# Twelve more expert slots ahead of the tail, and part of the mixed heads' masking moved from VectorE to ScalarE

**Profiler page.** One profiled execution on the slowest core, in us unless ns is written; L12 is line 12 of the kernel. 1 busy time (PEld: TensorE's weight loads), 2 busy tenths in 40 slices (PEclk: granted clock), 3 DMA queues, 4 the chain that ended last, 5 costly groups with the idle time before them and its releaser, 6 DMA issues.

```text
span 2532.6 us, 26006 instructions
## 1 busy us (share of the span) xinstructions
PE 2078.4 (82%) x8796; PEld 1567.8 (62%) x8796; DVE 1757.6 (69%) x3703; ACT 672.9 (27%) x1569; POOL 779.6 (31%) x539
## 2 busy tenths in 40 slices
PE   9999999999999999999999989997554545454454
PEld 7887788887878788777888868885111212121121
DVE  6751240002438789787787978677999999999987
ACT  2104212103442321771320235632111111111110
POOL 0000000000001244454443322135745556455551
PEclk9999999999999999999999999998767777777777
DMA  7764454443446699999999987488999999999996
GB/s 275 280 251 137 152 201 151 156 156 118 117 158 259 264 391 401 361 380 377 421 421 421 407 319 271 183 343 330 421 421 413 422 421 421 421 422 422 422 421 270
DMA packets 115924, 797.81 MB, mean 315 GB/s; under 512 B 14384, under 2 KB 17584, under 8 KB 20432
## 3 DMA queue, kind: packets, MB, share of 16 engines
q0 software_dynamic: 74448, 539.53, 52.2%
q1 hardware_dynamic: 41344, 256.62, 27.5%
HBM read 790.80 MB, written 5.29 MB: 314 GB/s over the span
## 4 chain that ended last, share of the span: by engine, by line
PE 55%; DVE 22%; DMA 12%; issue 7%; POOL 2%; ACT 2%; DVEq 0%; SPq 0%; POOLq 0%; ACTq 0%
PE PS L678 41%; DMA uv<-in_expert_uv,experts 8%; DVE uv L1714 5%; PE PS L675 4%; DMA reg<-in_expert_uv,experts 4%; DVE acc L1743 3%; DVE reg L1714 2%; PE PS L633 2%; DVE ring L1714 2%; POOL uv L606 1%; DMA uv<-x_tokens 1%; PE PS L839 1%; PE PS L843 1%; DVE reg L1655 1%; PE PS L829 1%
## 5 line engine op out<-in xcount | busy, mean ns | idle before, releaser
L678 PE MATMUL PS<-reg,ring 128*128 128x256 f32 x5984 | 1338.7, 383 | 30.5 <-ACT reg L1221 6.8
L678 PEld LDWEIGHTS PS<-reg,ring 128*128 128x128 f32 x5984 | 1134.6, 192 | 201.8 <-issue 44.4
L606 POOL DMA_INDIRECT uv<-in_expert_uv,experts x342 | 547.6, 1601 | 1593.5 <-DVE experts L1696 790.9
L633 PE MATMUL PS<-uv,spare 128*128 128x512 f32 x292 | 192.8, 818 | 236.8 <-ACT spare L1151 236.8
L1743 DVE SCALAR_TENSOR_TENSOR acc<-uv,coef,acc 128x1024 f32<-128x1024 f32 x265 | 340.5, 1285 | 9.4
L633 PEld LDWEIGHTS PS<-uv,spare 128*128 128x128 f32 x292 | 72.5, 263 | 358.4 <-issue 358.4
L1714 DVE CUSTOM_DVE_ANT_0 uv<-uv,h_tok 128x1024 f32<-128x1024 f32 x229 | 271.0, 1219 | 24.8 <-DMA uv<-in_expert_uv,experts 24.8
L1162 ACT ACTIVATE acts<-dots 128x2 f32<-128x2 f32 (+2 forms) x185 | 37.6, 203 | 746.8 <-DVE dots L1714 746.7
L633 PE MATMUL PS<-ring,spare 128*128 128x512 f32 x152 | 111.9, 900 | 90.6 <-ACT spare L1151 90.6
L2037 DVE TENSOR_TENSOR reg<-PS,reg 128x256 f32<-128x256 f32 x16 | 6.7, 422 | 204.8 <-PE PS L678 204.8
L1714 DVE CUSTOM_DVE_ANT_0 uv<-uv,reg 128x1024 f32<-128x1024 f32 x113 | 133.2, 1220 | 13.8 <-DMA uv<-in_expert_uv,experts 13.5
(11 more groups left out here) (294 smaller groups left out, 2038.3 us busy)
## 6 DMA issues: line engine op xcount, KB each, us to landing
ring<-in_weights SPq DMA_DIRECT2D x227, 1024.0 KB, 6.0
uv<-in_expert_uv,experts POOLq DMA_INDIRECT x342, 15.5
kv_half<-reg SPq DMA_DIRECT2D x1, 2052.0 KB, 11.0
reg<-kv_half SPq DMA_DIRECT2D x1, 2052.0 KB, 16.6
reg<-in_x_t SPq DMA_DIRECT2D x2, 1024.0 KB, 6.2
reg<-in_sub_t SPq DMA_DIRECT2D x2, 1024.0 KB, 4.8
reg<-in_expert_uv,experts POOLq DMA_INDIRECT x95, 24.9
toep<-rel_neg SPq DMA_DIRECT2D x11, 128.0 KB, 9.2
```

The lines of the kernel that those rows point to most:

```text
L606: gp.indirect_dma_start(UV[r], None, a["expert_uv_2"], bass.IndirectOffsetOnAxis(ap=experts[:, e % 256:e % 256 + 1], axis=0))\
L633: mm = pe.matmul(PS[:, 6 + j, :], diag[:, n % 4, :], UV[BUF[s]][:, D + 512 * j:D + 512 * j + 512], start=begins, stop=ends, **LAX)
L678: mm = pe.matmul(out_tile(n, t), w[:, t * P:(t + 1) * P], mv, start=first and k == order[0], stop=last and k == order[-1])
```

**Timings so far.**

| what | before |
|---|---|
| time, median of 3 runs | 2536.72 us (2535.89 to 2537.2) |
| the profiled execution's own time | 2534.45 us |
| its span in the profile | 2532.6 us |
| PE busy | 2078.4 us (82%) |
| DVE busy | 1757.6 us (69%) |
| ACT busy | 672.9 us (27%) |
| POOL busy | 779.6 us (31%) |
| HBM read | 790.80 MB |

**Task.**

```python
# stick-breaking heads
z = einsum('bhtd,bhsd->bhts', q, k) * scale
visible = s < t
log_keep = where(visible, log_sigmoid(-z), 0.0)
log_between = cumsum(log_keep, reverse=True) - log_keep
w = where(visible, exp(log_sigmoid(z) + log_between), 0.0)
out = einsum('bhts,bhsd->bhtd', w, v)
# experts: 128 slots (8 heads x 16) for each token
u = take(expert_u, ib, axis=0)
act = gelu(einsum('td,tkd->tk', xb, u))
vv = take(expert_v, ib, axis=0)
y = einsum('tk,tkd->td', gb * act, vv)
```

**Patch.** Six more half steps are called ahead of the tail, which are twelve slots: one behind each of mixed heads 1 and 5 (MORE_MIXED), one more behind the last block of OM, which stands ahead of WO2, and three in the query stage (MORE_QUERY). FOUR grows by eight slots, to slot 195, and FIRST_PE and WIDE move by twelve. In the mixed heads of the second half, the 512 logit columns that lie wholly in the past, of the 896 in all, need no mask: ScalarE now scales them out of PSUM (`far_logits`), and VectorE masks the other 384. In the same way the two mLSTM weight tiles of the past get bias and exponential from ScalarE in one instruction each, straight from PSUM; VectorE no longer adds their bias. Some semaphores are merged to make room for two new ones; that part of the diff is left out.

```diff
@@ -116,7 +116,7 @@
 
 
 NS = 4 * NSLOT
-FOUR = ((152, 188),)
+FOUR = ((152, 196),)
 IN_FOURS = set(itertools.chain(*(range(a, b) for a, b in FOUR)))
 GROUPS = [(s, s + (4 if s in IN_FOURS else 2)) for s in range(0, 2 * NSLOT, 2) if s not in IN_FOURS or s % 4 == 0] + [(s, s + 4) for s in range(2 * NSLOT, NS - 4, 4)] \
     + [(NS - 4, NS - 2), (NS - 2, NS - 1), (NS - 1, NS)]
@@ -125,7 +125,7 @@
 GROUP_OF = [g for g, (s0, s1) in enumerate(GROUPS) for _ in range(s0, s1)]
 
 
-FIRST_PE = 206
+FIRST_PE = 218
 
 
 def on_pe(s):
...
-NUV0, NUV1, WIDE = 7, 16, 212
+NUV0, NUV1, WIDE = 7, 16, 224
 CHANGE = ENTRIES.index(WIDE)
...
 MORE = (2, 6, 10, 14, 18)
-TICKS = [int(hf == 1 and (kind, i) not in NO_STEP) for hf, kind, i in SEQ]
+MORE_MIXED = (1, 5)
+MORE_QUERY = (2, 6, 10)
+TICKS = [int(hf == 1 and (kind, i) not in NO_STEP) + (1 if (hf, kind, i) == (1, OM, 1) else 0) for hf, kind, i in SEQ]
 _ends = list(itertools.accumulate(1 + apart for apart in APART))
-STEPS = _ends.index(sum(TICKS) + 4 + len(MORE)) + 1
+STEPS = _ends.index(sum(TICKS) + 4 + len(MORE) + len(MORE_MIXED) + len(MORE_QUERY)) + 1
 assert GROUPS[STEPS][0] <= FIRST_PE and STEPS < GROUP_OF[15 * TOPK]
...
+        ml_far, z_far = sem("ml_far"), sem("z_far")
...
                     if c:
                         pe.wait_ge(z_in, base + c)
+                        if hf:
+                            pe.wait_ge(z_far, c)
                     if c >= 3 and c % 2:
                         pe.wait_ge(ml_p, mb + c // 2)
                     for kt in range(nkt):
@@ -873,6 +877,8 @@
 
                 def ml_scores(e):
                     pe.wait_ge(z_in, base + min(2 * e + 3, NH2))
+                    if hf:
+                        pe.wait_ge(z_far, min(2 * e + 3, NH2))
                     if e:
                         pe.wait_ge(ml_p, mb + e)
                     else:
@@ -946,14 +952,16 @@
                     if c % 2 == 0:
                         ml_scores(c // 2)
                     else:
-                        pe.wait_ge(ml_arg, 8 * hf + nkt * (c // 2 + 1))
+                        pe.wait_ge(ml_arg, 8 * hf + 2 * (c // 2 + 1))
+                        if hf:
+                            pe.wait_ge(ml_far, 2 * (c // 2 + 1))
                     next(fill)
                     if c == NH2 - 1:
                         ml_values(NML - 1)
                     values(c)
                     if c % 2 and c < NH2 - 1:
                         ml_values(c // 2)
-                    if hf and c % 2 == 0:
+                    if hf and (c % 2 == 0 or c in MORE_MIXED):
                         next(experts_pe)
                 assert next(fill, None) is None
...
@@ -1113,6 +1121,8 @@
                         if t == 0:
                             for _ in range(TICKS[n - 1]):
                                 next(experts_pe)
+                        if hf and m - 2 in MORE_QUERY:
+                            next(experts_pe)
...
+                def far_logits(c):
+                    act.wait_ge(z_mm, base + c + 1)
+                    if c >= 2:
+                        act.wait_ge(sb_exp, base + c - 1)
+                    act.activation(zb[c % 2][:, 0:2 * T], PSF[:, 0:2 * T], ACT.Copy, scale=HD2 ** -0.5).then_inc(z_far, 1)
+
                 def soft(c):
                     a_ = ab[c % 3]
+                    if hf:
+                        far_logits(c)
                     act.wait_ge(z_in, base + c + 1)
                     if base + c >= 3:
                         act.wait_ge(y_mm, base + c - 2 if c >= 3 else base)
+                    if hf:
+                        act.wait_ge(z_far, c + 1)
                     act.activation(a_, zb[c % 2], ACT.Abs).then_inc(sb_ln, 1)
                     act.wait_ge(sb_ln, 3 * (base + c) + 1)
                     act.activation(a_, a_, ACT.Exp, scale=-1.0).then_inc(sb_ln, 1)
@@ -1468,8 +1488,13 @@
                         .then_inc(evac_sem(n, t), 1)
 
                 def ml_exps(e):
-                    act.wait_ge(ml_arg, 8 * hf + nkt * (e + 1))
-                    act.activation(wts[:, 0:ncausal(hf)], wts[:, 0:ncausal(hf)], ACT.Exp).then_inc(ml_exp, 1)
+                    act.wait_ge(ml_arg, 8 * hf + 2 * (e + 1))
+                    if hf:
+                        for kt in range(2):
+                            act.activation(wts[:, T * kt:T * kt + T], PS[:, 7, 0:T], ACT.Exp, bias=b_cols[:, kt, e:e + 1])\
+                                .then_inc(ml_far, 1)
+                    near = slice(2 * T * hf, ncausal(hf))
+                    act.activation(wts[:, near], wts[:, near], ACT.Exp).then_inc(ml_exp, 1)
...
                     settle()
+                    if hf and c in MORE_MIXED:
+                        owe(1)
...
@@ -2147,7 +2176,9 @@
                     dve.wait_ge(z_mm, base + c + 1)
                     if c >= 2:
                         dve.wait_ge(sb_exp, base + c - 1)
-                    dve.scalar_tensor_tensor(zb[c % 2], PSF[:, 0:ncol], HD2 ** -0.5, neg, ALU.mult, ALU.add).then_inc(z_in, 1)
+                    near = slice(2 * T * hf, ncol)
+                    dve.scalar_tensor_tensor(zb[c % 2][:, near], PSF[:, near], HD2 ** -0.5, neg[:, near], ALU.mult, ALU.add)\
+                        .then_inc(z_in, 1)
 
                 def softplus(c):
                     dve.wait_ge(sb_ln, 3 * (base + c) + 3)
@@ -2159,11 +2190,10 @@
                         dve.wait_ge(ml_mm, mb + e)
                     else:
                         dve.wait_ge(b_copy, 2 * hf + 1)
-                    for kt in range(nkt):
+                    for kt in range(2 * hf, nkt):
                         at_, qs = causal(hf, kt)
-                        mask = neg[:, at_] if kt < 2 * hf else after[:, 0:at_.stop - at_.start]
-                        dve.scalar_tensor_tensor(wts[:, at_], PS[:, 7, qs], b_cols[:, kt, e:e + 1], mask,
-                                                 ALU.add, ALU.add).then_inc(ml_arg, 1)
+                        dve.scalar_tensor_tensor(wts[:, at_], PS[:, 7, qs], b_cols[:, kt, e:e + 1],
+                                                 after[:, 0:at_.stop - at_.start], ALU.add, ALU.add).then_inc(ml_arg, 1)
...
                     if c % 2 and c < NH2 - 1:
                         tick(hf, VM if c < 4 else OM, c // 2 % 2)
+                        if hf and c in MORE_MIXED:
+                            next(experts_dve)
                     if c % 2 == 0:
                         if hf:
                             next(experts_dve)
@@ -2269,6 +2301,8 @@
                             top_list(0, 16 * tt + m, TT * m + tt)
                     if m % 2 == 0:
                         tick(hf, PQ, m // 2)
+                    if hf and m - 1 in MORE_QUERY:
+                        next(experts_dve)
```

More of the change, by code:

```diff
@@ L385, in build @@
         corner = sem("corner")
-        rel_loaded, rel_turned, rel_stored, q_turned = (sem(n) for n in (
-            "rel_loaded", "rel_turned", "rel_stored", "q_turned"))
+        rel_loaded, turned, rel_stored = (sem(n) for n in ("rel_loaded", "turned", "rel_stored"))
         s_mm, s_max, s_exp, s_rinv, s_norm, p_xpose, p_copy, pv_mm, y_done = (sem(n) for n in (
@@ L411, in build @@
         stored_last = sem("stored_last")
-        gate2_out, gate2_in = sem("gate2_out"), sem("gate2_in")
+        gate2_row = sem("gate2_row")
         uv_in = [sem(f"uv_in{r}") for r in range(NUV1)]
@@ L498, in _ @@
                 if (hf, kind, i) == (0, V1, 0):
-                    sp.wait_ge(rel_turned, 1)
+                    sp.wait_ge(turned, 1)
                     sp.dma_start(rel_neg, REL).then_inc(rel_stored, 16)
@@ L533, in _ @@
                     sp.wait_ge(mod_done, 2)
-                    sp.dma_start(bass.AP(gate2_dram.tensor, 0, [[1, P], [P, KT]]), mod[:, 40:48], allow_slow_non_contiguous=True).then_inc(gate2_out, 16)
+                    sp.dma_start(bass.AP(gate2_dram.tensor, 0, [[1, P], [P, KT]]), mod[:, 40:48], allow_slow_non_contiguous=True).then_inc(gate2_row, 16)
                 if (hf, kind, i) == (0, WO2, 0):
-                    sp.wait_ge(gate2_out, 16)
-                    sp.dma_start(gate2[:, :], bass.AP(gate2_dram.tensor, 0, [[0, P], [1, D]])).then_inc(gate2_in, 16)
+                    sp.wait_ge(gate2_row, 16)
+                    sp.dma_start(gate2[:, :], bass.AP(gate2_dram.tensor, 0, [[0, P], [1, D]])).then_inc(gate2_row, 16)
                 if (kind, i) == (PQ, 0):
@@ L1751, in finish @@
                 if t == 0:
-                    dve.wait_ge(gate2_in, 16)
+                    dve.wait_ge(gate2_row, 32)
                 if shared:
@@ L1951, in half @@
                     dve.wait_ge(rel_loaded, 16)
-                    dve.tensor_scalar(REL, REL, -1.0, None, ALU.mult).then_inc(rel_turned, 1)
-                    dve.tensor_scalar(q_gain[:, :], col("q_g"), -HD1 ** -0.5, None, ALU.mult).then_inc(q_turned, 1)
-                    dve.wait_ge(q_turned, 1)
+                    dve.tensor_scalar(REL, REL, -1.0, None, ALU.mult).then_inc(turned, 1)
```

(2 more changed lines are left out.)

**Outcome.** The kernel needs nearly the same time, 0.38% more.

The changed kernel takes 2546.31 us (median of 7 runs, 2544.3 to 2547.73), the kernel before 2536.72 us: a ratio of 1.0038, 95% interval 1.0029 to 1.0047. It is slower by 9.6 us where 10 us less was forecast.

What follows compares the result with a forecast made beforehand. The prediction took the tail to be bound by gather transfers, with DMA engines full at 421 GB/s. It summed -30 (tail) + 3 (mixed heads) + 11 (WO2) + 6 (query stage) = -10 us, 2527 us, range 2513 to 2540 us.

Steps and rivals of the forecast that it cites:

- The tail, 30 us for twelve slots: In the tail, bound by gather transfers at 421 GB/s: twelve slots fewer at 2.49 us each take 30 us off.
- WO2, 11 us: In WO2, whose end waits for VectorE: about 13.5 us more work, less 2.5 us idle time, so 11 us longer.
- The query stage, 6 us: In the query stage: 6 us longer, as ScalarE's queue can delay query tiles and fewer gathers are ready for the tail.
- The mixed heads, 3 us: In the mixed heads: 3 us longer; VectorE gets about 10 us more and 8 us less, half steps back to back.
- The way to a slower kernel that the prediction named: Ahead of the tail: 7 buffers cannot refill, VectorE waits for gathers, stages grow 36 us or more, 2543 us; slower 0.16.

**Why the prediction was wrong.**

The time moved to the other side: 2527 us was forecast, 2546.3 us was measured, and the range ended at 2540. Of the four terms of the sum three held.

- **The tail, 30 us for twelve slots: right.** It lost 29.3 us (789.72 to 760.45), at an unchanged 421 GB/s.
- **WO2, 11 us: right.** It grew by 12.1 us (28.07 to 40.17), for the reason given: VectorE sets its end (TensorE waited 5.3 us for its last sums), and got 12.9 us more to do there (22.89 to 35.81), with the routing step among it. Two small errors offset each other: 13.5 us of work were forecast, and VectorE's idle time was to shrink by 2.5 us and shrank by 0.8.
- **The query stage, 6 us: right.** It grew from 66.26 to 72.39 us, and one of the reasons given is in the trace: ScalarE, waiting for dots, held up the query tiles, and TensorE waited 4.5 us for its copies, where it had not waited for them before.
- **The mixed heads, 3 us: this step failed.** They grew by 19.4 us (120.60 to 139.97). The step weighed VectorE's work, about 10 us added and 8 us taken away, and that was right: its busy time there rose by 2.7 us. It left out the engine between a half step of dots and the next one of accumulation. The GELU is ScalarE's, and the kernel lets ScalarE owe it until the end of the next head. Behind head 1 the new half step is one of dots, and the accumulation follows early in head 2 on VectorE, ahead of that head's mLSTM product; ScalarE reached the GELU only after all its own work of head 2. VectorE stood for 10.86 us, TensorE behind it for 7.05 us. It is TensorE that sets the pace of the heads: before the change it was busy for 115.82 of their 120.60 us, so that a stand of it lengthens them whatever VectorE's sum of work is.

**The main cause of the slowdown is that wait.** With the GELU moved to right behind the exponential of head 2, and nothing else changed, the wait vanished, the heads got 9.9 us shorter, and the kernel took 2536.2 us, as much as before the change (ratio 1.0002, 0.9992 to 1.0012). All other stages stayed within 0.4 us. So the wait is worth the whole loss of 9.6 us, and about half of the 19 us between the forecast and the measured time. Of the 9.9 us, 7.1 us are TensorE no longer standing and 2.8 us its shorter busy time for the same matmuls (122.44 to 119.61): behind the stand its granted clock had been 0.50, 1.2 in place of 2.4 GHz. The Trainium skill, page "PSUM — Partial Sum Buffer", section "Engine vs sequencer instructions", says that the queues of ScalarE and VectorE are strict FIFO; the trace agrees, as the GELU, whose dots had been ready since 1576.3 us, began only at 1590.5, behind a wait of 5.0 us for a tile that it does not need.

**Why the change would not have paid without that wait either.** The tail's 29 us were given back where VectorE, or the order in which engines wait for one another, set the pace: 12 us in WO2, 6 us in the query stage, and still 9.5 us over the kernel before in the heads. By the busy times of TensorE those 9.5 us are 5.7 us of standing and 3.8 us of slower matmuls. The trace of the kernel with the early GELU has a stand of 5.7 us behind head 5: VectorE waits 3.6 us for a second late GELU there, and then has the accumulation of 5.25 us to do ahead of what TensorE waits for. That this is the cause is read from the trace; no run took it away. With the two half steps behind heads 1 and 5 left out the kernel took 2541.3 us: eight slots in WO2 and the query stage cost 23.7 us there and brought 19.5 us. Only the query stage had room: with the masking and its three half steps alone the kernel took 2529.2 us (ratio 0.9973, 0.9962 to 0.9984). These two kernels differ by the one half step of two slots ahead of WO2. Against the kernel before, timed with each, the first took 5.1 us more and the second 5.7 us less, so this half step cost some 11 us net, about as much as the wait behind head 1; the forecast had seen its cost and booked it against all twelve slots together.

**The way to a slower kernel that the prediction named** was that 7 buffers could not refill and that VectorE would wait for gathers. In the changed kernel it did not happen: one dot product waited 0.26 us for its gather. The size that it gave, 36 us or more of growth ahead of the tail, came true (37.6 us), but by another way: VectorE waited for ScalarE, and the gathers waited for VectorE (17.67 us ahead of the first one behind that wait), with the DMA engines at 0.58 of their time in the heads. A small piece of the named way showed in another kernel: with the half steps behind heads 1 and 5 left out, two dot products in WO2 waited 4.2 us for gathers.

**The masking moved to ScalarE** was credited with 8 us of VectorE's time, and 7.4 us were measured. Alone it shortens the heads by 2.5 us, and the kernel by no more than can be measured (2534.0 us, ratio 0.9991, 0.9982 to 1.0001). With the slots in place it is worth nothing: undone, the kernel took 2546.2 us. VectorE then had 7.4 us more and ScalarE 6.4 us less to do in the heads, the wait for the GELU shrank from 10.86 to 7.87 us, and the heads got 1.0 us longer.

Open: the profiled execution of the changed kernel reached the heads 3.6 us later than that of before. With the masking alone it was 3.6 us as well, with the half steps behind heads 1 and 5 left out 2.4 us, with the early GELU 1.2 us, with VectorE masking everything again 1.0 us, with the query slots and the masking alone 4.9 us. This does not follow the parts of the change; whether it is scatter, or a small cost of what all of them share, was not tried.

**What to carry to other kernels.**

When a piece of work is a relay over several engines, costing it on the engine that does most of it is not enough: for each hand-over find the place in the other engine's queue where its part stands, and what stands ahead of it there. Two pieces put next to each other on one engine need their middle part next to them on the other; a list of waits that names a small instruction (here a GELU of 0.20 us) with a long wait shows where that was missed. And price each group of moved slots by the stage that takes it: six slots put into the query stage cost 8.1 us there and saved 12.4 us in the tail, while one half step of two slots ahead of WO2, which VectorE paced, cost some 11 us net.

**What the runs showed of the hardware.**

TensorE's matmuls were slower behind a stand. Behind the one of 7.05 us its granted clock was 0.50 for 5.6 us, the level of 1.2 GHz, and six matmuls of 64x256 took 2.90 us where eight had taken 1.78 us ahead of it. The stand was worth 9.9 us of stage time, not 7.05.

A switch of ScalarE's function table took hardly longer than the load itself: from the end of the copy at 1589.22 us to the start of the GELU at 1590.53 lie 1.31 us, of which the load is 1.28. The Trainium skill, page "ScalarE: Activation LUTs", section "What ACT_TABLE_LOAD costs", gives 1283 ns for the load, which agrees, and 1380 ns more for a drain with each switch; that second part does not show between these instructions, and the measurement decides here.
